# Half of each expert's down product as three rounded products, in a routed feed-forward on one core

## The chip, the cores and the metric

The kernel runs on one core of one Trainium2 chip. The time is device microseconds of one execution. The core's engines run side by side, each with its own program in a fixed order: TensorE (PE: products; PEld: its weight loads), VectorE (DVE), ScalarE (ACT), GpSimd (POOL, here gathers and scatters) and SyncE (SP, the queue of the plain transfers). They meet only at semaphores.

## The reference

Two transformer blocks over 512 tokens of width 1024 in float32. The change lies in the first block's feed-forward: a router picks 8 of 64 experts for each token, and a shared expert serves all.

```python
def moe_ffn(h, w_router, b_router, w_gu, w_down, w_sh_gu, w_sh_down):
    scores = jax.nn.sigmoid((h @ w_router).astype(jnp.float32))
    sel = scores + b_router.astype(jnp.float32)
...
    _, top_e = lax.top_k(sel, TOP_K)
    w = jnp.take_along_axis(scores, top_e, axis=1)
    w = w / jnp.sum(w, axis=-1, keepdims=True) * ROUTED_SCALE
...
    def expert_block(acc, blk):
        tok, wts, e = blk
        out = swiglu(h_pad[tok], w_gu[e], w_down[e])
        return acc.at[tok].add(out * wts[:, None].astype(out.dtype)), None
...
    return acc[:N] + swiglu(h, w_sh_gu, w_sh_down)
```

`swiglu` is `silu(h @ gate) * (h @ up)` times the down weights. An expert's gate and up weights are 1024 x 512 together (2 MB), its down weights 256 x 1024 (1 MB).

## The kernel before

The feed-forward is the function `moe`. Its expert loop takes one expert after the other (`over_experts`, L1551: the first four and the last four written out, the rest in a loop of four bodies), and each engine has its own `body(i, u)` for the expert e = 4i + u. A body mixes the steps of several experts, so that each engine works ahead of the next.

An expert serves up to 128 tokens in its ordinary block. The steps of one expert, in the order of the data:

- `onehot` (DVE, L1996): a table that tells which token sits in which slot, in four pieces. `find` (PE, L2226) multiplies it with the token numbers, `indices` (DVE, L2004) reads the numbers out, and POOL's `gather` (L1690) brings the rows from DRAM.
- `turn` (PE, L2235): the gathered rows are transposed into PSUM. `x_high` (ACT, L1781) copies them to fp32r, a rounded form of float32, and `x_rest` (DVE, L2036) subtracts that from the rows: the sum of both parts is the full number.
- `w_high` (ACT, L1773) and `w_rest` (DVE, L2028) split the gate and up weights likewise, in two halves of 128x2048.
- `gate_up` (PE, L2247 to L2251): for each of eight slices, three fp32r products: high by high, high by rest, rest by high.
- silu (ACT, L1787), `hidden` (DVE, L2042: gate times up), `turn_hidden` (PE, L2258), `copy_hdt` (ACT, L1808: the turned hidden rows out of PSUM).
- `down` (PE, L2269): for each half j of the 1024 columns, two products of 128x512 in plain float32, one for each half k of the 256 hidden columns. A plain float32 product leaves two records of L2269 in the trace.
- `scaled_out` (ACT, L1794) multiplies by the router's weight, and POOL's scatter (L1699) adds the rows into a sum in DRAM.

PE's body for expert e does `gate_up(e)`, `turn(e+1)`, `find(e+3)`, `down(e-1)`, `turn_hidden(e)`. DVE's does `w_rest(e+1)`, `hidden(e)`, `place(e-1)`, `x_rest(e+1)`, `indices(e+3)`, `onehot(e+4)`. ACT's does `w_high(e+1)`, silu, `x_high(e+1)`, `scaled_out(e-1)`, `copy_hdt(e)`.

An expert with more than 128 tokens gets a further block. Before the body of the expert ahead of it, DVE, PE and POOL run `find_further` (`block_ahead`, L1577): DVE makes a table (L2048), PE multiplies (L2286), DVE reads the numbers (L2052 to L2055), POOL gathers. In the expert's own body PE turns these rows in two halves (`further_turn`, L2298); the second half waits until `indices(e+3)` is done, since it uses that step's bank. `further` (DVE, L2060) splits the further rows, and their gate/up and down products (L2309 on) follow.

The down weights have two slots of 1 MB (`dnslot`), the gate/up weights four of 2 MB. SP refills a down slot when the down product two experts back is done (L1644), a gate/up slot when a product has begun (L1641). The residual X is four tiles of 128x1024; while the experts run it lies untouched in the core's memory. At the end of the loop SP brings the scattered sums back (L1655) and the first weight units of the next block (L1658), which that block's first step on ACT waits for (L2610).

## Time and profile before

| | |
|---|---|
| three runs | 2159.59, 2160.59, 2163.52 us (median 2160.59) |
| profiled execution: span, first to last instruction | 2159.3 us |
| mean granted TensorE clock over the span | 0.988 |
| busy: PE, DVE, ACT, POOL | 2064.3, 1225.8, 964.7, 243.5 us |
| expert loop | about 574 to 1295 us of the span |

The page gives no time of the profiled execution beyond its span. The busy times say which engine is nearly always at work; what a change in one stage is worth is read from that stage's windows and from the waits in its timeline. In a timeline, a row is a start, a duration, the engine, the line, the operation with its output and input, and how many instructions are merged in it; in brackets stands the idle time of the engine before it, and what ended it. A row that merges several lasts from the first one's start to the last one's end.

### The profile page before, as it was taken

How to read it: one execution, taken by the hardware profiler on the slowest of the kernel's cores; microseconds unless marked ns; L12 is line 12 of the kernel's file. 1: busy time of each engine (PE TensorE's matmuls, PEld its weight loads, DVE VectorE, ACT ScalarE, POOL GpSimd, SP SyncE). 2: the span in 40 equal slices, each digit the busy share in tenths (PEclk: the TensorE clock that was granted, in tenths of full speed). 3: DMA queues.
4: the chain of work that ended last, by engine and by line, in shares of the span. 5: the costliest groups of instructions: out<-in, count | busy, mean ns of one | idle time of the engine just before them, and what ended most of it. 6: DMA issues, size and time to landing. Idle time of an engine off the chain costs nothing.

```text
span 2159.3 us, 32847 instructions
## 1 busy us (share of the span) xinstructions
PE 2064.3 (96%) x12130; PEld 1676.7 (78%) x12131; DVE 1225.8 (57%) x2038; ACT 964.7 (45%) x1349; POOL 243.5 (11%) x217
## 2 busy tenths in 40 slices
PE   7998979999999899999989999999999999999998
PEld 3787977889766566777666666998988898899898
DVE  3858578446766547667756656456652344423433
ACT  4337375233366456666656654335332224312322
POOL 0004023000222222222223220000000000000000
PEclk9999999999999999999999999999999999999999
DMA  9831111263689779999989974211122223222221
GB/s 354 288 114 44 56 59 60 81 258 125 268 309 333 251 231 348 339 359 362 364 282 343 370 254 175 95 62 57 59 79 89 87 79 111 95 98 97 82 95 59
DMA packets 76667, 392.52 MB, mean 182 GB/s; under 512 B 16321, under 2 KB 32833, under 8 KB 46049
## 3 DMA queue, kind: packets, MB, share of 16 engines
q1 hardware_dynamic: 57506, 357.33, 44.5%
q0 software_dynamic: 19008, 33.22, 6.2%
q8 instruction: 87, 1.43, 0.3%
q14 instruction: 66, 0.54, 0.1%
HBM read 384.03 MB, written 42.48 MB: 198 GB/s over the span
## 4 chain that ended last, share of the span: by engine, by line
PE 66%; DVE 4%; ACT 2%; issue 2%; DMA 2%; SPq 0%; DVEq 0%; POOLq 0%; ACTq 0%
PE bank L3330 16%; PE bank L2269 9%; PE bank L2247 5%; PE bank L2251 5%; PE bank L2250 5%; PE bank L3013 3%; PE bank L3014 3%; PE bank L3015 3%; PE bank L2999 2%; PE bank L2998 2%; PE bank L3000 2%; PE bank L2235 2%; PE bank L2203 1%; DMA ffn_sums<-moe_work 1%; DVE moe_gu_rest L2028 1%
## 5 line engine op out<-in xcount | busy, mean ns | idle before, releaser
L2615 DVE TENSOR_TENSOR b_w_rest<-ring,b_w_high 128x2048 fp32r<-128x2048 f32 x63 | 144.4, 2292 | 182.0 <-ACT b_w_high L2610 181.6
L2269 PE MATMUL bank<-moe_work 128*128 128x512 f32 x512 | 237.5, 605 | 0.0
L2247 PE MATMUL bank<-moe_gu_high,moe_x_high 128*128 128x512 f32 x512 | 208.6, 407 | 15.4 <-issue 9.0
L2028 DVE TENSOR_TENSOR moe_gu_rest<-moe_work,moe_gu_high 128x2048 fp32r<-128x2048 f32 x64 | 143.8, 2289 | 114.3 <-ACT moe_gu_high L1773 114.2
L2028 DVE TENSOR_TENSOR moe_gu_rest<-ring,moe_gu_high 128x2048 fp32r<-128x2048 f32 x64 | 143.8, 2289 | 105.9 <-ACT moe_gu_high L1773 105.9
L2251 PE MATMUL bank<-moe_gu_high,moe_x_rest 128*128 128x512 f32 x512 | 202.5, 395 | 0.0
L2250 PE MATMUL bank<-moe_gu_rest,moe_x_high 128*128 128x512 f32 x512 | 202.0, 395 | 0.0
L2610 ACT ACTIVATE b_w_high<-ring 128x2048 fp32r<-128x2048 f32 x63 | 120.5, 1912 | 176.7 <-PE bank L3330 126.8
L3014 PE MATMUL bank<-b_w_rest,b_h_high 128*128 128x256 f32 x608 | 173.1, 285 | 0.0
L2269 PEld LDWEIGHTS bank<-moe_work 128*128 128x128 f32 x512 | 92.4, 191 | 89.9 <-issue 89.5
L3013 PE MATMUL bank<-b_w_high,b_h_high 128*128 128x256 f32 x544 | 157.3, 289 | 2.2 <-DVE b_h_rest L2645 1.1
L3015 PE MATMUL bank<-b_w_high,b_h_rest 128*128 128x256 f32 x544 | 155.0, 285 | 0.0
L1794 ACT ACTIVATE moe_work<-bank,moe_work 128x512 f32<-128x512 f32 x124 | 78.6, 685 | 158.2 <-PE bank L2269 147.5
L3330 PE MATMUL bank<-b_w_high,hidden_high 128*128 128x256 f32 x512 | 144.9, 283 | 0.0
L3330 PE MATMUL bank<-b_w_rest,hidden_high 128*128 128x256 f32 x512 | 144.6, 283 | 0.0
L3330 PE MATMUL bank<-b_w_high,hidden_rest 128*128 128x256 f32 x512 | 143.5, 280 | 0.0
L2247 PEld LDWEIGHTS bank<-moe_gu_high,moe_x_high 128*128 128x128 f32 x512 | 97.0, 189 | 36.8 <-issue 14.5
L1773 ACT ACTIVATE moe_gu_high<-ring 128x2048 fp32r<-128x2048 f32 x64 | 119.3, 1922 | 7.1 <-PE bank L2247 7.1
L1773 ACT ACTIVATE moe_gu_high<-moe_work 128x2048 fp32r<-128x2048 f32 x64 | 119.2, 1919 | 6.5 <-PE bank L2247 6.5
L1690 POOL DMA_INDIRECT moe_work<-h_rows,moe_work x64 | 71.9, 1123 | 408.6 <-DVE moe_work L2008 398.5
L3014 PEld LDWEIGHTS bank<-b_w_rest,b_h_high 128*128 128x128 f32 x608 | 116.1, 191 | 0.2
L2251 PEld LDWEIGHTS bank<-moe_gu_high,moe_x_rest 128*128 128x128 f32 x512 | 96.9, 189 | 23.2
(509 smaller groups left out, 4968.0 us busy)
## 6 DMA issues: line engine op xcount, KB each, us to landing
ring<-in_stream_dram SPq DMA_DIRECT2D x105, 1024.0 KB, 4.9
moe_work<-in_experts_dram SPq DMA_DIRECT2D x32, 2048.0 KB, 12.2
moe_work<-in_experts_dram SPq DMA_DIRECT2D x64, 1024.0 KB, 7.2
ring<-in_experts_dram SPq DMA_DIRECT2D x32, 2048.0 KB, 13.7
X<-in_stream_dram SPq DMA_DIRECT2D x16, 512.0 KB, 7.8
mixer_work<-in_stream_dram SPq DMA_DIRECT2D x16, 512.0 KB, 6.5
X<-in_x_dram SPq DMA_DIRECT2D x8, 512.0 KB, 8.7
ffn_sums<-mixer_work SPq DMA_DIRECT2D x8, 512.0 KB, 5.5
```

What stands on the lines that cost most here:

```text
L1773: nc.scalar.activation(WH[o % 2][h], guslot[o % 4][:, HALF * h:HALF * (h + 1)], ACT.Copy).then_inc(s["w_high"], 1)
L2028: v.tensor_tensor(WL[o % 4][h], guslot[o % 4][:, HALF * h:HALF * (h + 1)], WH[o % 2][h], ALU.subtract).then_inc(s["w_rest"], 1)
L2247: first = mm(banks[2][:, :], xh[:, k, :], wh[h][:, c], start=(k == 0), stop=False)
L2250: mm(banks[2][:, :], xh[:, k, :], wl[h][:, c], start=False, stop=False)
L2251: last = mm(banks[2][:, :], xl[:, k, :], wh[h][:, c], start=False, stop=(k == KD - 1))
L2269: product = mm(banks[bank + j][:, :], HDT[o % 2][:, k, :], w[:, k, 512 * j:512 * (j + 1)], start=(k == 0), stop=(k == 1))
L2610: nc.scalar.activation(high_at(u), raw(u), ACT.Copy).then_inc(s["w_high"], 1)
L2615: nc.vector.tensor_tensor(WL[u % FEED], raw(u), high_at(u), ALU.subtract).then_inc(s["w_rest"], 1)
L3013: mm(out, HH[:, k, at], high[:, k, :], start=(k == 0), stop=False)
L3014: mm(out, HH[:, k, at], rest[:, k, :], start=False, stop=False)
L3015: last = mm(out, HL[:, k, at], high[:, k, :], start=False, stop=(k == KD - 1))
L3330: ins = mm(bank, a, b, start=(first and i == 0), stop=(final and i == 2))
```

## The change

The second half (k = 1) of each down product becomes three fp32r products; the first half stays plain.

- `copy_hdt` is two copies of 128x128, the second half of the turned hidden rows to fp32r (HDTH) and the first half as it is (HDT). `hdt_rest` (DVE) subtracts HDTH from the rows in PSUM.
- `dn_high` (ACT) copies the second half of the expert's down weights, 128x1024, to fp32r (DH), and `dn_rest` (DVE) subtracts it, in place in the slot (DL).
- One of the two DH buffers takes the place of X's last tile. So SP stores that tile to a new place in DRAM ahead of the feed-forward's weight loads, and loads it back after the next-to-last down product, ahead of the next block's first weight unit. DVE's first step of the router and ACT's first `dn_high` wait for the store, and the last mix into X for the load.
- `w_rest` is called once per half: the first half stands where both stood, the second behind `x_rest`.
- `onehot` is one operation of 128x512 in place of four of 128x128.
- `turn_hidden` and `down_ready` wait for the new steps' counts. The further blocks' down product is done the same way.

```diff
             a = ROWS["b_router"][0]
-            sp.dma_start(BR, rows[0:1, a:a + NE].to_broadcast([P, NE])).then_inc(s["row_in"], 16)
+            sp.dma_start(BR, rows[0:1, a:a + NE].to_broadcast([P, NE])).then_inc(s["rows_moved"], 16)
+            sp.dma_start(dram["last_rows"][:, :], X[:, NT - 1, :]).then_inc(s["rows_moved"], 16)
             sp.dma_start(unit(LOADU[1]), stream[LOADU[1]]).then_inc(s_unit[1], 16)
...
             sp.wait_ge(s["dn_done"], NE - 1)
+            sp.wait_ge(s["rows_moved"], 32)
+            sp.dma_start(X[:, NT - 1, :], dram["last_rows"][:, :]).then_inc(s["rows_moved"], 16)
             unit_in(0)
...
                 after(act, "dn_done", i, o - 2, 1)
-                nc.scalar.activation(HDT[o % 2], grid(banks[3][:, 0:256], 2), ACT.Copy).then_inc(s["hdt_ready"], 1)
+                nc.scalar.activation(HDTH[o % 2], banks[3][:, P:2 * P], ACT.Copy).then_inc(s["down_highs"], 1)
+                nc.scalar.activation(HDT[o % 2], banks[3][:, 0:P], ACT.Copy).then_inc(s["down_highs"], 1)
+            def dn_high(i, o):
+                act.wait_ge(s_dn[o % 2], 16 * (o // 2 + 1) + 32 * i)
+                after(act, "dn_done", i, o - 2, 1)
+                if isinstance(i, int) and 4 * i + o == 0:
+                    act.wait_ge(s["rows_moved"], 32)
+                nc.scalar.activation(DH[o % 2], dnslot[o % 2][:, D:2 * D], ACT.Copy).then_inc(s["down_highs"], 1)
...
                     x_high(i, u + 1)
+                dn_high(i, u)
                 woven_block(act, i, u, done, first_further, later_further, ordinary)
...
             link(last)
-            dve.wait_ge(s["row_in"], 16)
+            dve.wait_ge(s["rows_moved"], 32)
             dve.wait_ge(s["scores_ready"], 1)
...
                 after(dve, "idx_done", i, o - 2, 1)
-                for t in range(NT):
-                    last = v.tensor_scalar(ONEHOT[o % 2][:, t, :], DEALT, PM[:, t, index(i, o)], None, ALU.is_equal)
-                last.then_inc(s["onehot"], 1)
+                v.tensor_tensor(ONEHOT[o % 2], DEALT.rearrange("p (a q) -> p a q", a=1).to_broadcast([P, NT, P]),
+                                PM[:, :, index(i, o)].to_broadcast([P, NT, P]), ALU.is_equal).then_inc(s["onehot"], 1)
...
-            def w_rest(i, o):
-                for h in range(2):
-                    after(dve, "w_high", i, o, 1 + h, 2)
-                    v.tensor_tensor(WL[o % 4][h], guslot[o % 4][:, HALF * h:HALF * (h + 1)], WH[o % 2][h],
-                                    ALU.subtract).then_inc(s["w_rest"], 1)
+            def w_rest(i, o, h):
+                after(dve, "w_high", i, o, 1 + h, 2)
+                v.tensor_tensor(WL[o % 4][h], guslot[o % 4][:, HALF * h:HALF * (h + 1)], WH[o % 2][h],
+                                ALU.subtract).then_inc(s["w_rest"], 1)
+            def dn_rest(i, o):
+                after(dve, "down_highs", i, o, 1, 3)
+                v.tensor_tensor(DL[o % 2], dnslot[o % 2][:, D:2 * D], DH[o % 2], ALU.subtract).then_inc(s["down_rests"], 1)
+            def hdt_rest(i, o):
+                after(dve, "down_highs", i, o, 3, 3)
+                v.tensor_tensor(HDTL[o % 2], banks[3][:, P:2 * P], HDTH[o % 2], ALU.subtract).then_inc(s["down_rests"], 1)
...
                 v.tensor_tensor(HIDX, SGX, banks[7][:, 256:512], ALU.mult).then_inc(s["x_hid"], 1)
+                dve.wait_ge(s["x_he"], 2 * n + 2)
+                v.tensor_tensor(HDTXL, banks[7][:, P:2 * P], HDTXH, ALU.subtract).then_inc(s["x_hid"], 1)
...
                 if exists(i, u + 1):
-                    w_rest(i, u + 1)
+                    w_rest(i, u + 1, 0)
                 hidden(i, u)
...
                     x_rest(i, u + 1)
+                    w_rest(i, u + 1, 1)
                 if exists(i, u + 3):
                     indices(i, u + 3)
+                dn_rest(i, u)
                 if exists(i, u + 4):
...
                 more_blocks(dve, i, u, done, find_further, further)
+                hdt_rest(i, u)
...
             weighted(3)
+            dve.wait_ge(s["rows_moved"], 48)
             mixed(3)
...
                 after(pe, "hid_ready", i, o, 1)
-                after(pe, "hdt_ready", i, o - 1, 1)
+                after(pe, "down_highs", i, o - 1, 3, 3)
+                after(pe, "down_rests", i, o - 1, 2, 2)
                 for k in range(2):
...
             def down_ready(i, o, bank=4):
-                after(pe, "hdt_ready", i, o, 1)
+                after(pe, "down_highs", i, o, 3, 3)
+                after(pe, "down_rests", i, o, 2, 2)
                 if bank == 4:
...
+            def down_products(bank, j, k, o, plain, high, rest):
+                c = slice(512 * j, 512 * (j + 1))
+                if k == 0:
+                    return mm(bank[:, :], plain, dnslot[o % 2][:, c], start=True, stop=False)
+                mm(bank[:, :], high, DH[o % 2][:, c], start=False, stop=False)
+                mm(bank[:, :], high, DL[o % 2][:, c], start=False, stop=False)
+                return mm(bank[:, :], rest, DH[o % 2][:, c], start=False, stop=True)
             def down_part(i, o, j, k, bank=4):
-                w = dnslot[o % 2].rearrange("p (k c) -> p k c", k=2)
-                product = mm(banks[bank + j][:, :], HDT[o % 2][:, k, :], w[:, k, 512 * j:512 * (j + 1)],
-                             start=(k == 0), stop=(k == 1))
+                product = down_products(banks[bank + j], j, k, o, HDT[o % 2], HDTH[o % 2], HDTL[o % 2])
                 if (j, k) == (1, 1):
...
             def further_turn_hidden(n):
-                pe.wait_ge(s["x_hid"], n + 1)
+                pe.wait_ge(s["x_hid"], 2 * n + 1)
                 for k in range(2):
...
             def further_down(i, u, n):
-                pe.wait_ge(s["x_he"], n + 1)
+                pe.wait_ge(s["x_he"], 2 * n + 2)
+                pe.wait_ge(s["x_hid"], 2 * n + 2)
+                after(pe, "down_rests", i, u, 1, 2)
                 pe.wait_ge(s_dn[u % 2], 16 * (u // 2 + 1) + 32 * i)
-                w = dnslot[u % 2].rearrange("p (k c) -> p k c", k=2)
                 for j in range(2):
                     for k in range(2):
-                        last = mm(banks[6 + j][:, :], HDTX[:, k, :], w[:, k, 512 * j:512 * (j + 1)],
-                                  start=(k == 0), stop=(k == 1))
+                        last = down_products(banks[6 + j], j, k, u, HDTX, HDTXH, HDTXL)
                     last.then_inc(s["x_dn"], 1)
```

How the order moves, first on DVE, in the loop's body for an expert with an odd number (names of tiles as in the list above; `moe_work` is the common working tile, `bank` a PSUM bank, `ring` and `moe_work` hold the raw weights). Before:

```order
L2028 TENSOR_TENSOR moe_gu_rest_5531<-ring,moe_gu_high_5523 128x2048
L2028 TENSOR_TENSOR moe_gu_rest_5532<-ring,moe_gu_high_5524 128x2048
L2042 TENSOR_TENSOR moe_work<-moe_work,bank 128x256
L2020 COPY moe_work<-moe_work 128x1
L2021 TENSOR_SCALAR moe_work<-moe_work 128x1
L2036 TENSOR_TENSOR moe_x_rest_5521<-bank,moe_x_high_5519 128x512 x2
L2007 TENSOR_REDUCE moe_work<-bank 128x2
L2008 TENSOR_SCALAR moe_work<-moe_work 128x1
L1999 TENSOR_SCALAR onehot_5538<-dealt_slots,moe_work 128x128 x4
```

and in the change:

```order
L2047 TENSOR_TENSOR moe_gu_rest_5531<-ring,moe_gu_high_5523 128x2048
L2071 TENSOR_TENSOR moe_work<-moe_work,bank 128x256
L2040 COPY moe_work<-moe_work 128x1
L2041 TENSOR_SCALAR moe_work<-moe_work 128x1
L2065 TENSOR_TENSOR moe_x_rest_5521<-bank,moe_x_high_5519 128x512 x2
L2047 TENSOR_TENSOR moe_gu_rest_5532<-ring,moe_gu_high_5524 128x2048
L2027 TENSOR_REDUCE moe_work<-bank 128x2
L2028 TENSOR_SCALAR moe_work<-moe_work 128x1
L2053 TENSOR_TENSOR moe_down_rest_5547<-moe_work,moe_down_high_5545 128x1024
L2019 TENSOR_TENSOR onehot_5538<-dealt_slots,moe_work 128x512
```

The second weight rest has moved behind `hidden`, `place` and `x_rest`, ahead of the indices; `dn_rest` stands between indices and one-hot. At the end of the same body, behind the branch round the further block, and where the next body's search for further rows begins:

```order
L1596 UNCONDITIONAL_BRANCH
L2058 TENSOR_TENSOR moe_hidden_rest_5543<-bank,moe_hidden_high_5541 128x128
L1587 TENSOR_LOAD moe_work
L1588 COMPARE_AND_BRANCH
L1589 ISA
L2077 TENSOR_SCALAR onehot_further<-dealt_slots,moe_work 128x128 x4
```

`hdt_rest` is new there: it stands ahead of the table for further rows (L2077, before L2048). On PE the ordinary down product was

```order
L2269 MATMUL bank<-moe_work 128x512 x4
L2258 MATMUL bank<-const_52,moe_work 128x128 x2
```

and is now

```order
L2309 MATMUL bank<-moe_work 128x512
L2310 MATMUL bank<-moe_down_high_5544,moe_hidden_high_5540 128x512
L2311 MATMUL bank<-moe_down_rest_5546,moe_hidden_high_5540 128x512
L2312 MATMUL bank<-moe_down_high_5544,moe_hidden_rest_5542 128x512
L2309 MATMUL bank<-moe_work 128x512
L2310 MATMUL bank<-moe_down_high_5544,moe_hidden_high_5540 128x512
L2311 MATMUL bank<-moe_down_rest_5546,moe_hidden_high_5540 128x512
L2312 MATMUL bank<-moe_down_high_5544,moe_hidden_rest_5542 128x512
L2295 MATMUL bank<-const_52,moe_work 128x128 x2
```

so four plain products have become two plain and six fp32r ones, with `turn_hidden` behind them as before.

## Rows read from the trace of the kernel before

**Rows 1.** The page: the chain that ended last, its shares by line.
```profile
PE bank L3330 16%; PE bank L2269 9%; PE bank L2247 5%; PE bank L2251 5%; PE bank L2250 5%; PE bank L3013 3%; PE bank L3014 3%; PE bank L3015 3%; PE bank L2999 2%; PE bank L2998 2%; PE bank L3000 2%; PE bank L2235 2%; PE bank L2203 1%; DMA ffn_sums<-moe_work 1%; DVE moe_gu_rest L2028 1%
```

**Rows 2.** Windows: length, busy PE, PEld, DVE, ACT, POOL, clock, DMA, GB/s.
```profile
894.00:1093.00 199.00, 196.41 (x883) 137.52 (x882) 138.37 (x261) 127.28 (x155) 51.09 (x39) 1.00 1.00 360
...
1160.00:1260.00 100.00, 100.00 (x451) 70.22 (x450) 70.10 (x125) 64.75 (x78) 28.06 (x20) 1.00 1.01 367
...
5.00:25.00 20.00, 18.35 (x79) 7.00 (x80) 1.91 (x6) 0.78 (x1) 0.00 (x0) 1.00 1.02 419
729.50:737.00 7.50, 7.41 (x26) 5.90 (x27) 4.50 (x2) 3.71 (x2) 2.60 (x2) 0.77 1.02 419
```

**Rows 3.** Timeline of PE through one expert of the loop.
```profile
904.92 0.48 PE L2247 MATMUL bank<-moe_gu_high,moe_x_high 128*128 128x512 f32 x1
...
908.51 0.40 PE L2247 MATMUL bank<-moe_gu_high,moe_x_high 128*128 128x512 f32 x1
...
909.20 0.39 PE L2247 MATMUL bank<-moe_gu_high,moe_x_high 128*128 128x512 f32 x1
...
910.59 1.03 PE L2235 MATMUL bank<-const,moe_work 128*128 128x128 f32 x8
...
915.22 0.48 PE L2247 MATMUL bank<-moe_gu_high,moe_x_high 128*128 128x512 f32 x1
```

**Rows 4.** Timelines of DVE, ACT and POOL through the same expert.
```profile
908.45 4.49 DVE L2028 TENSOR_TENSOR moe_gu_rest<-moe_work,moe_gu_high 128x2048 fp32r<-128x2048 f32 x2 [3.09 <-ACT moe_gu_high L1773]
912.86 0.42 DVE L2042 TENSOR_TENSOR moe_work<-moe_work,bank 128x256 f32<-128x256 f32 x1
...
913.32 1.28 DVE L2036 TENSOR_TENSOR moe_x_rest<-bank,moe_x_high 128x512 fp32r<-128x512 f32 x2
...
914.77 0.86 DVE L1999 TENSOR_SCALAR onehot<-dealt_slots,moe_work 128x128 bf16<-128x128 f32 x4
...
906.23 0.39 ACT L1808 ACTIVATE moe_work<-bank 128x256 f32<-128x256 f32 x1
...
910.79 0.38 ACT L1787 ACTIVATE moe_work<-bank 128x256 f32<-128x256 f32 x1 [0.56 <-PE bank L2251]
911.66 1.08 ACT L1781 ACTIVATE moe_x_high<-bank 128x512 fp32r<-128x512 f32 x2 [0.49 <-PE bank L2235]
...
915.83 1.06 POOL L1690 DMA_INDIRECT moe_work<-h_rows,moe_work  x1 [6.53 <-DVE moe_work L2008]
```

**Rows 5.** DMA issues from 1160 to 1260: count, KB each, median us to landing.
```profile
moe_work<-in_experts_dram SPq DMA_DIRECT2D x9, 1024.0 KB, 8.4
...
moe_work<-h_rows,moe_work POOLq DMA_INDIRECT x10, 11.4
```

**Rows 6.** Timeline of the search for the further rows of expert 47.
```profile
1090.30 1.12 DVE L2048 TENSOR_SCALAR onehot_further<-dealt_slots,moe_work 128x128 bf16<-128x128 f32 x4
...
1092.75 0.47 PE L2247 MATMUL bank<-moe_gu_high,moe_x_high 128*128 128x512 f32 x1 [1.01 <-DVE adarow L2055]
```

**Rows 7.** Timelines of the further blocks of experts 14 (first row) and 47.
```profile
738.58 1.29 DVE L2036 TENSOR_TENSOR moe_x_rest<-bank,moe_x_high 128x512 fp32r<-128x512 f32 x2 [0.61 <-ACT moe_x_high L1781]
...
1113.04 0.66 PE L2298 MATMUL bank<-const,HT 128*128 128x128 f32 x4 [2.74 <-DVE moe_work L2008]
...
1113.53 1.88 PE L2269 MATMUL bank<-moe_work 128*128 128x512 f32 x4
...
1115.25 0.38 PE L2258 MATMUL bank<-const,moe_work 128*128 128x128 f32 x2
```

**Rows 8.** Timelines at the loop's end and start; in the middle, a DMA issue.
```profile
1302.77 1.91 ACT L2610 ACTIVATE b_w_high<-ring 128x2048 fp32r<-128x2048 f32 x1 [4.12 <-DMA ring<-in_stream_dram]
...
ffn_sums<-mixer_work SPq DMA_DIRECT2D x8, 512.0 KB, 5.5
...
545.63 0.42 DVE L1946 TENSOR_TENSOR moe_work<-moe_work 128x256 f32<-128x256 f32 x1
...
557.06 0.55 PE L2214 MATMUL bank<-moe_work,const 128*128 128x64 f32 x4
```

More of the change, by code:

```diff
@@ L178, in program @@
             "sums": [nc.dram_tensor(f"ffn_sums{k}", [TOK, D], F32) for k in range(2)],
+            "last_rows": nc.dram_tensor("residual_last_tile", [P, D], F32),
         }
@@ L1471, in moe @@
     PM = take(4 * 68).rearrange("p (t e) -> p t e", t=4)
-    DEALT = mem["place"]("dealt_slots", AT_WORK + WORK_MOE + 2624, P)[:, :]
+    DEALT = mem["place"]("dealt_slots", AT_WORK + WORK_MOE + 1584, P)[:, :]
     EXACT = AT_WORK + WORK_MOE
     R = mem["place"]("selected", EXACT, 4 * 68 * NSEL, BF16)[:, :].rearrange("p (t e c) -> p t e c", t=4, c=NSEL)
-    ONEHOT = [grid(mem["place"](f"onehot{k}", EXACT + 1088 + 512 * k, 512, BF16)[:, :], 4) for k in range(2)]
-    ONEHOTX = grid(mem["place"]("onehot_further", EXACT + 2112, 512, BF16)[:, :], 4)
+    ONEHOT = [grid(mem["place"](f"onehot{k}", EXACT + 816 + 256 * k, 512, BF16)[:, :], 4) for k in range(2)]
+    ONEHOTX = grid(mem["place"]("onehot_further", EXACT + 1328, 512, BF16)[:, :], 4)
     CNT = take(NE).bitcast(I32)
-    SG, HID, HDT = take(256), take(256), [grid(take(256), 2) for _ in range(2)]
+    SG, HID, HDT = take(256), take(256), [take(P) for _ in range(2)]
+    HDT_AT = at[0]
+    take(256)
+    HDTH = [exact(f"hidden_high{k}", AT_WORK + HDT_AT + P * k, P) for k in range(2)]
+    HDTL = [exact(f"hidden_rest{k}", AT_WORK + WORK + P * k, P) for k in range(2)]
+    DH = [exact(f"down_high{k}", o, D) for k, o in enumerate((AT_X + (NT - 1) * D, EXACT + 1712))]
+    DL = [exact(f"down_rest{k}", AT_WORK + 2 * GU + DN * k + D, D) for k in range(2)]
     TOKI, ROWI = take(4).bitcast(I32), take(4).bitcast(I32)
@@ L1502, in moe @@
     HIDX = EXR[:, 516:772]
-    SGX, HDTX = EXR[:, 0:256], grid(EXR[:, 256:512], 2)
+    SGX, HDTX = EXR[:, 0:256], EXR[:, 256:384]
+    HDTXH, HDTXL = (exact(f"hidden_further_{n}", AT_ADAROW + o, P) for n, o in (("high", 384), ("rest", 776)))
     IDXX, WCX = [EXR[:, 512 + k:513 + k].bitcast(I32) for k in range(2)], [EXR[:, 514 + k:515 + k] for k in range(2)]
@@ L1819, in further_hidden @@
                 act.wait_ge(s["x_ht"], n + 1)
-                nc.scalar.activation(HDTX, grid(banks[7][:, 0:256], 2), ACT.Copy).then_inc(s["x_he"], 1)
+                nc.scalar.activation(HDTXH, banks[7][:, P:2 * P], ACT.Copy).then_inc(s["x_he"], 1)
+                nc.scalar.activation(HDTX, banks[7][:, 0:P], ACT.Copy).then_inc(s["x_he"], 1)
             def further_out(u, n):
@@ L2101, in _ @@
             shared_hidden(0)
-            w_rest(0, 0)
+            w_rest(0, 0, 0)
+            w_rest(0, 0, 1)
             shared_hidden(1)
```

4 lines of the change are left out of this document (2 added, 2 removed).

## The prediction

> **What bounds the kernel now.** Times below count from the span's start, and "+x" is x us after the first gate/up product of the expert in hand. I read the chain of waits first: the reader is to see that two thirds of the chain that ended last is TensorE's, and that the down product, line 2269, is the expert loop's largest share of it [rows 1]. The windows come next. From 894 to 1093 us and from 1160 to 1260 us PE is busy 99 and 100% of the time, DVE 70% and ACT 65%; but the DMA engines are busy there too, share 1.00 and 1.01, at 360 and 367 GB/s [rows 2]. So in the loop two things stand at their limit side by side, and a saving on PE counts only as far as the transfers follow. The sum below goes against the profiled execution's span, 2159.3 us; the median of the runs, 2160.6, is 1.3 above it, and I add the sum to the median.
>
> The timeline of one expert gives the period: 904.92 to 915.22, 10.3 us [rows 3]. Engines' programs run in a fixed order, so what I need is where each step stands in it. DVE: both rests of the gate/up weights from +3.5 to +8.0, `hidden` +7.9, the rests of the gathered rows +8.4 to +9.7, indices, then the one-hot table, which ends at +10.7 [rows 4]. ACT: the copy of the turned hidden rows +1.3, silu ends +6.25, the splits of the gathered rows +6.7 to +7.8 [rows 4].
>
> **The change, part by part.**
>
> (1) The products. A plain product of 128x512 costs 0.86 us: two of them (four records) from 1113.53 to 1115.25 [rows 7]. The three fp32r products that replace each second one have the form of gate/up's, of which three take 0.69: 908.51 to 909.20 [rows 3]. Two are replaced in each down product: 2 x (0.86 - 0.69) = 0.33 us with the unrounded pitches. Each of 64 experts has one such product, and the three with more than 128 tokens (14, 15 and 47, by the trace's three further blocks) a second one. In six periods something other than PE's work decides (2 and 3 below); in the other 58 PE has no idle time. **-19.1**.
>
> (2) DVE's longer body, where PE waits for its end. Before an expert with over 128 tokens, DVE makes the table for its further rows after its whole body, and PE stands still until the indices are found: the table starts at 1090.30, 0.16 after the one-hot's end, and PE's next gate/up waits 1.01 for the last step [rows 6]. Now `hidden` can run when silu is done, +6.3 to +6.7; `place` to +7.0; the rests of the rows, held by ACT's split, +7.35 to +8.6; the second weight rest 2.25, to +10.85; indices to +11.2; `dn_rest` (128x1024, priced as two of the 128x512 at 1.28 for two, or half a 128x2048, 1.12: 1.2) to +12.4; the one-hot as one 128x512 (0.64 by the same row, where four pieces took 0.86) to +13.0; `hdt_rest`, 0.2, to +13.2. The copy that it waits for is done at about +12, so it adds only itself. Against +10.7 the find starts 2.4 later, three times, and these periods get nothing of (1): **+7.2**.
>
> (3) The further blocks. PE's second half of the turn there waits for the indices: 2.74 idle at expert 47 [rows 7]. The second weight rest now stands ahead of the indices. At 14, DVE waited for ACT's split before the rests of the rows (0.61 idle), so these come no earlier and all 2.3 go onto the indices; I take 15 like it. At 47 DVE was late, so the rests of the rows come earlier and the indices are 1.3 late; then `dn_rest` and the one-hot stand before the further rows' rests, which makes 1.5. With 2.4, 2.4, 1.5, and six down products of 0.33 saved in these periods: **+4.3**. Nothing hides (2) and (3), since PE is what waits.
>
> (4) The clock. From 729.5 to 737, just after such a find, the granted clock was 0.77 in the mean [rows 2], part of it at 1.2 GHz, the rest at 2.4; that is 7.5 x 0.23 = 1.7 us lost. The finds' idle times get longer. After the find of 47 there was no such stretch, so I count one more: **+1.7**, bounds 0 and 5.1 (three).
>
> (5) The parked tile. 512 KB at 419 GB/s [rows 2] are 1.25 us, twice. At the end the load goes ahead of the first weight unit of the next block, for which ACT waits 4.12 us there [rows 8]: it costs its whole length, 1.3 (bounds 0 and 2). At the start DVE's biased scores, at 545.63, wait for the store, which takes 5.5 from issue to landing: some 1.4 late, with DVE's whole routing chain behind them. PE comes to its first product with the mask at 557.06 without idle, so the mask was there and has cover; bounds 0 and 1.4, and I take 0.3. **+1.6**.
>
> (6) The transfers. With (1) the period would be 9.95 us and the rate in the loop 367 x 10.28/9.95 = 379 GB/s. Nothing in the loop shows that rate over a long stretch; 419 is shown, but for plain loads alone [rows 2]. In the two full stretches (299 us, 29 periods x 0.33) at most 9.6 can be lost. Some slip is free. The down weights land 8.4 after their issue [rows 5], near +8.6; `dn_high` wants them at +7.8, so ACT already waits about 0.8 there, but `dn_rest`'s turn comes at +11.2, and with a copy of 1.06 (two halves of 1.08 [rows 4]) a landing at +10.1 costs DVE nothing, and about 1 us more stays within DVE's idle time. That is 2.5 us in each stretch that PE doesn't see: 9.6 - 2 x 2.5 = **+4.6**, bounds 0 and 9.6.
>
> Free by this reading: ACT's added 1.3 (65% busy, 7.9 of 9.95 us then), DVE's added 1.2 (8.5 of 9.95). Their cover is thin on DVE: its body ends at +13.2, and its next weight rest starts 3.5 into the next period, at +13.5. Each tenth more than 0.3 is passed on to the next `hidden`, which has 0.5. The second weight rest now comes at +10.85, after the next gate/up has begun (+9.95), but its second half only wants it 2.8 later.
>
> Sum: -19.1 + 7.2 + 4.3 + 1.7 + 1.6 + 4.6 = +0.3. **2161 us, no change.** (About 0.2%, 4.3 us, is what a measurement of this kernel can tell from none.)
>
> The Trainium skill's page "DMA: Bandwidth & Descriptors", section "Specifications", speaks against the change more strongly: between HBM and SBUF it puts the limit of one core at about 358 GB/s, under which no period here could get shorter. The trace shows 360 and 367 over long stretches and 419 for plain loads, so it doesn't bear that limit out; by it the sum would lose all of (6)'s 9.6, an estimate of 2166; the first rival has its chance.
>
> **Rivals.**
> - *Slower: the transfers bind wholly.* 1.00 of DMA share at 360 is already the wall, no period in the full stretches gets shorter, and 9.6 instead of 4.6 is lost: +5.0. Indices come 1.3 later too: a gather issued at 915.83 lands 11.4 later, 927.2, and its turn is some three periods after the index, at 910.59 + 2 x 10.3 = 931.2; 4.0 us of slack become 2.0, and a late gather lets PE idle, with a clock stretch like (4) behind it. Two of these, +3.4. Time 2169. For it: the shares of 1.00 and 1.01. Against: 419 elsewhere. It decides from the point where the gather or the down weights land 2 us later than now.
> - *Faster: the transfers follow and the clock stays.* (6) and (4) are 0: -6.3, 2154.6. For it: the find of 47 left the clock alone. Against: the shares again.
> - *Faster by much:* DVE's body costs PE nothing either, since idle time on DVE takes it up: without (2), (3)'s waits, (4) and (6) it is -19.1 - 2.0 + 1.6, about 2141. Against: PE's waits in [rows 6, 7] name DVE.
> - *It doesn't do what it says:* fp32r products in this place cost what one record lasts, 0.40, not the pitch of 0.23: 1.19 for three, 0.33 more than the plain one, 64 x 2 x 0.33 = +42, above 2200. Against: gate/up's pitch [rows 3].
>
> **How the numbers follow.** The forecast 0.43, its own range 2156 to 2165; slower through the transfers 0.30; faster 0.20; faster by much 0.05; not as it says 0.02. The range, 2150 to 2176, holds the forecast, most of the faster case, and the slower one with (4) at its upper bound; it leaves out about 0.1 to 0.15. Faster by over 0.2% (under 2156.3): 0.17 of the 0.20, all of 0.05, 0.04 of the forecast's, 0.26. Slower (over 2164.9): 0.28 + 0.02 + 0.06 = 0.36. Within: 0.38.
>
> **What would show it.** Right: periods of 9.95 where the DMA share is below 1 and near 10.2 in the full stretches; the find's table 2.4 later against its expert's start; the wait of [rows 7] longer by 1.3 to 2.4; ACT's wait at the ring load near 5.4; rates near 380. Wrong: periods of 10.3 with PE idle before the turn or the down product (transfers), DVE idle shrinking to nothing before the weight rests (its chain has become the bound), three down products pitched over 0.25, or new stretches of low clock elsewhere.

## The result, and the profile after

Ten runs of each: the changed kernel 2169.53 us in the median (2166.19 to 2174.84), the kernel before 2165.53 (2155.68 to 2169.31). The ratio is 1.0038, 95% interval 1.0022 to 1.0054: slower by 0.4%, some 8 us (5 to 12 by the interval; the two medians lie 4.0 apart). The forecast was no change, 2161, within 2150 to 2176. The range held; "no change" did not, and one term of the sum was far off. The runs of one and the same kernel lie up to 14 us apart, so kernels are compared below by their ratio to the kernel before, run beside them on the same chip.

The profiled executions' spans are 2159.3 before and 2164.4 after. The stretch between the first gate/up product of expert 0 and that of expert 63, called the loop below, grew by 6.6 us; the rest became 1.5 shorter. First windows of the kernel before (length, busy PE, PEld, DVE, ACT, POOL, clock, DMA share, GB/s): the loop, and its three stretches at 1.2 GHz.

```profile
574.43:1282.95 708.52, 683.07 (x3020) 476.06 (x3021) 459.94 (x844) 425.33 (x517) 177.13 (x129) 0.99 0.89 317
617.10:620.50 3.40, 3.32 (x8) 2.67 (x9) 0.57 (x1) 2.51 (x2) 0.82 (x1) 0.50 1.05 332
729.75:733.15 3.40, 3.40 (x9) 2.62 (x9) 0.90 (x1) 2.84 (x2) 2.60 (x2) 0.50 1.05 421
763.90:767.30 3.40, 3.40 (x6) 1.33 (x5) 1.56 (x4) 0.60 (x1) 0.74 (x1) 0.50 0.01 2
```

The same of the changed kernel: the loop, a full stretch as in [rows 2], and the seven stretches at 1.2 GHz.

```profile
573.80:1288.95 715.15, 673.27 (x3151) 507.01 (x3151) 539.55 (x783) 488.14 (x645) 239.49 (x129) 0.97 0.87 314
...
900.00:1060.00 160.00, 160.00 (x773) 121.78 (x772) 136.66 (x194) 123.76 (x161) 68.24 (x33) 1.00 1.01 368
711.30:718.10 6.80, 4.33 (x13) 3.45 (x14) 2.65 (x10) 2.91 (x2) 3.24 (x3) 0.50 0.94 331
728.40:735.20 6.80, 4.22 (x13) 3.33 (x14) 3.03 (x10) 3.09 (x2) 3.43 (x3) 0.50 0.64 230
745.40:748.80 3.40, 3.40 (x9) 2.30 (x8) 1.76 (x3) 0.62 (x3) 0.86 (x1) 0.51 0.13 30
769.30:776.20 6.90, 4.83 (x13) 3.31 (x14) 4.91 (x7) 0.95 (x4) 2.66 (x2) 0.51 0.28 33
1093.60:1100.40 6.80, 5.99 (x14) 4.77 (x15) 2.51 (x3) 3.71 (x2) 2.63 (x2) 0.50 0.76 269
1117.50:1124.30 6.80, 5.97 (x15) 4.22 (x16) 3.67 (x7) 1.04 (x3) 1.17 (x1) 0.50 0.48 114
...
615.75:619.15 3.40, 3.40 (x8) 2.64 (x9) 0.80 (x1) 2.74 (x2) 1.59 (x1) 0.50 0.82 269
```

These rows split the loop into three parts. PE's idle time is length less busy time. Work at 1.2 GHz takes about twice as long (near 1121 us in the changed kernel the fp32r products of a down product follow each other at 0.43, elsewhere at 0.23), so I take half of the busy time there as the clock's price, an estimate. The rest is PE's work at 2.4 GHz.

| us | before | after | difference |
|---|---|---|---|
| loop | 708.5 | 715.15 | +6.6 |
| PE's work at 2.4 GHz | 678.0 | 657.2 | -20.8 |
| PE idle | 25.45 | 41.9 | +16.4 |
| clock: half of 10.1, half of 32.1 | 5.1 | 16.1 | +11.0 |

So the products gave what they promised, and it was spent on waits and, behind the waits, on the clock. The view of PE's waits in the loop names them (`issue` is a wait for which the profile shows nothing that PE waited for); before (us in total, times, longest):

```profile
PE bank L2247 <- issue: 9.0, 6, 3.1
PE bank L2298 <- DVE moe_work L2008: 6.3, 3, 2.7
PE bank L2286 <- DVE onehot_further L2048: 3.8, 3, 1.6
```

and after (L2343 is the second half of the further turn, L2331 the search for further rows, L2283 gate/up):

```profile
PE bank L2343 <- DVE moe_work L2028: 11.9, 3, 4.0
PE bank L2331 <- DVE onehot_further L2077: 11.8, 3, 4.2
PE bank L2283 <- issue: 9.2, 5, 3.6
...
PE bank L2271 <- DMA moe_work<-h_rows,moe_work: 0.7, 2, 0.5
```

The waits for the indices grew by 5.6, those for the table by 8.0. An ordinary expert after, PE's timeline; against [rows 3]:

```profile
908.25 0.48 PE L2283 MATMUL bank<-moe_gu_high,moe_x_high 128*128 128x512 f32 x1
...
916.05 0.39 PE L2311 MATMUL bank<-moe_down_rest,moe_hidden_high 128*128 128x512 f32 x1
916.28 0.40 PE L2312 MATMUL bank<-moe_down_high,moe_hidden_rest 128*128 128x512 f32 x1
916.51 1.02 PE L2309 MATMUL bank<-moe_work 128*128 128x512 f32 x2
...
918.21 0.48 PE L2283 MATMUL bank<-moe_gu_high,moe_x_high 128*128 128x512 f32 x1
```

The fp32r products follow each other at 0.23, and the period is 9.96. It stays there through the full stretch, where the transfers now run at 368 GB/s over 160 us. On this the Trainium skill's page "DMA: Bandwidth & Descriptors", section "Specifications", gives about 358 for a core, as half of what a memory stack gives two; the row shows 368 for this kernel's one core, so the measurement decides. Last, the search for the further rows of expert 47, against [rows 6], on all engines:

```profile
1089.09 1.06 ACT L1827 ACTIVATE moe_down_high<-moe_work 128x1024 fp32r<-128x1024 f32 x1 [2.59 <-DMA moe_work<-in_experts_dram]
...
1091.32 0.68 DVE L2019 TENSOR_TENSOR onehot<-dealt_slots,moe_work 128x512 bf16<-128x512 f32 x1
1091.35 0.28 ACT L1820 ACTIVATE moe_work<-bank 128x128 f32<-128x128 f32 x1
1091.92 0.28 DVE L2058 TENSOR_TENSOR moe_hidden_rest<-bank,moe_hidden_high 128x128 fp32r<-128x128 f32 x1
1092.21 0.87 DVE L2077 TENSOR_SCALAR onehot_further<-dealt_slots,moe_work 128x128 bf16<-128x128 f32 x4
1093.14 0.25 PE L2331 MATMUL bank<-selected,onehot_further 128*128 x4 [4.24 <-DVE onehot_further L2077]
```

The hidden rows' rest starts right behind the one-hot, without waiting for ACT's copy (done at 1091.63), and the table right behind it. What lateness there is comes from ACT's wait of 2.59 for the down weights, for which DVE's rest of them waited 0.29. PE stands still for 4.24 and then, for DVE's reading, 1.0 more; the stretch at 1.2 GHz begins right there, at 1093.6.

### The profile page after: what moved, and what is told of

Same layout as the page of the kernel before. It is cut to its first block, busy times and chain, and to the rows that moved or that the text cites. A ratio compares the mean times of both kernels' runs of the same rounds, so it can differ in the third digit from the quotient of the medians.

```text
span 2164.4 us, 33313 instructions
## 1 busy us (share of the span) xinstructions
PE 2056.0 (95%) x12264; PEld 1709.9 (79%) x12265; DVE 1310.4 (61%) x1977; ACT 1028.9 (48%) x1480; POOL 305.0 (14%) x217
## 4 chain that ended last, share of the span: by engine, by line
PE 63%; DVE 4%; DMA 4%; issue 2%; ACT 2%; POOLq 0%; SPq 0%; DVEq 0%; ACTq 0%
PE bank L3375 16%; PE bank L2283 5%; PE bank L2286 5%; PE bank L2287 5%; PE bank L2309 4%; PE bank L3058 3%; PE bank L3060 3%; PE bank L3059 3%; PE bank L3043 2%; PE bank L3044 2%; PE bank L3045 2%; PE bank L2271 2%; DMA moe_work<-h_rows,moe_work 1%; PE bank L2312 1%; PE bank L2310 1%
## 5 line engine op out<-in xcount | busy, mean ns | idle before, releaser
L2283 PE MATMUL bank<-moe_gu_high,moe_x_high 128*128 128x512 f32 x512 | 210.7, 412 | 17.2 <-issue 9.2
L1710 POOL DMA_INDIRECT ffn_sums<-moe_work x62 | 157.2, 2536 | 89.0 <-issue 48.9
L2309 PE MATMUL bank<-moe_work 128*128 128x512 f32 x256 | 137.5, 619 | 2.1 <-issue 2.1
L1701 POOL DMA_INDIRECT moe_work<-h_rows,moe_work x64 | 80.0, 1249 | 358.0 <-DVE moe_work L2028 347.6
L2283 PEld LDWEIGHTS bank<-moe_gu_high,moe_x_high 128*128 128x128 f32 x512 | 98.2, 192 | 40.1 <-issue 17.4
L2286 PEld LDWEIGHTS bank<-moe_gu_rest,moe_x_high 128*128 128x128 f32 x512 | 98.3, 192 | 20.0
```

The lines of the kernel that those rows point to most:

```text
L1710: nc.gpsimd.indirect_dma_start(out=dram["sums"][o % 2][:, :], out_offset=bass.IndirectOffsetOnAxis(ap=ROWI[:, o % 4:o % 4 + 1].bitcast(U32 ...
L2283: first = mm(banks[2][:, :], xh[:, k, :], wh[h][:, c], start=(k == 0), stop=False)
L2286: mm(banks[2][:, :], xh[:, k, :], wl[h][:, c], start=False, stop=False)
L2309: return mm(bank[:, :], plain, dnslot[o % 2][:, c], start=True, stop=False)
```

## The experiments

My theory: DVE's new order makes PE wait longer at six places (three searches, three further blocks), and each such wait brings a stretch of low clock. The rivals: the transfers take the gain; the early `hidden`, for which the second weight rest was moved, is needed; the low clock has nothing to do with PE's waits. In the table, from the views of windows and waits over each profiled loop: its length, PE's idle time, in it the waits for the table, the indices and PE's own instructions (`issue`, ahead of gate/up), and the clock's price, reckoned as above. All but the ratio comes from one execution each, and e8 shows below how far two executions of one loop can lie apart.

| run | ratio to before (95%) | loop | idle | table | indices | instr. | clock |
|---|---|---|---|---|---|---|---|
| before | 1 | 708.5 | 25.5 | 3.8 | 6.3 | 9.0 | 5.1 |
| change | 1.0038 (1.0022, 1.0054) | 715.2 | 41.9 | 11.8 | 11.9 | 9.2 | 16.1 |
| e1 | 1.0022 (1.0005, 1.0039) | 718.6 | 40.2 | 11.0 | 6.2 | 10.9 | 18.7 |
| e3 | 0.9981 (0.9966, 0.9996) | 702.4 | 32.9 | 6.0 | 6.2 | 10.4 | 9.5 |
| e4 | one run | 710.1 | 38.0 | 11.3 | 11.9 | 7.3 | 15.4 |
| e6 | 0.9943 (0.9920, 0.9965) | 693.9 | 27.5 | 4.1 | 5.3 | 6.0 | 8.0 |
| e7 | one run | 694.8 | 26.9 | 2.7 | 5.3 | 2.4 | 9.7 |
| e8 | one run | 712.9 | 25.4 | 3.7 | 6.3 | 8.6 | 9.7 |
| e9 | 0.9984 (0.9972, 0.9996) | 704.3 | 33.2 | 12.6 | 11.9 | 2.4 | 14.9 |
| e10 | 0.9960 (0.9944, 0.9977) | 696.6 | 15.9 | 3.4 | 1.6 | 3.7 | 1.5 |
| e11 | 0.9876 (0.9859, 0.9894) | 678.1 | 11.7 | 1.2 | none | 2.7 | 0 |

**e1: both weight rests ahead of hidden again.**

```diff
                 if exists(i, u + 1):
                     w_rest(i, u + 1, 0)
+                    w_rest(i, u + 1, 1)
                 hidden(i, u)
...
                     x_rest(i, u + 1)
-                    w_rest(i, u + 1, 1)
```

> The changed kernel with one thing undone: both halves of the gate/up rests stand before hidden again. Theory (the place of DVE's steps sets the length of PE's waits, and these waits bring the low clock): DVE's body ends near +12.2 instead of +13.2, so the three waits for the table of further rows fall from 11.8 to about 8.5 us together, the three waits for the indices in the further blocks from 11.9 to about 6.5; stretches of low clock between 700 and 1130 us from six to two to four. Time 8 to 15 us under the change, ratio to the kernel before about 0.998. Rival (hidden has to come early): ordinary periods grow from 9.96 to 10.1 or more, and the time stays at the change's or rises.

The waits for the indices came back to 6.2, as expected. The rest of the theory did not hold: the table's waits only fell to 11.0, the stretches of low clock between 700 and 1130 us stayed six, and new waits came:

```profile
PE bank L2331 <- DVE onehot_further L2077: 11.0, 3, 5.0
PE bank L2283 <- issue: 10.9, 6, 4.1
PE bank L2283 <- DVE moe_x_rest L2065: 6.8, 9, 1.6
```

PE waited for the rests of the gathered rows in nine places (three in the change, 3.2 us together), five of them between 970 and 1084 in the full stretch. My reading of the trace: late down weights hold ACT (26.5 us between 960 and 1090), ACT holds both weight rests, and these now stand ahead of `hidden`; no run tests it alone. By it the second rest's move isn't idle: it keeps late transfers away from `hidden`, and costs in the further blocks. The ratio, 1.0022, lies at the lower end of the change's interval: no clear gain.

**e2 and e5: PE kept busy in the six waits.** The diff is e2's; e5 has four plain products, `mm(banks[7][:, :], ident, mem["const1"][:, 256:768])` (bank 4 in the second place), instead of each 28 transposes:

```diff
                 p = u % 2
+                for f in range(28):
+                    nc.tensor.transpose(banks[7][:, P * (f % 2 + 2):P * (f % 2 + 3)], ident, ident)
                 pe.wait_ge(sx["x_p"][p], n + 1)
...
                     if h:
+                        after(pe, "out_act", i, u - 2, 2, 2)
+                        for f in range(28):
+                            nc.tensor.transpose(banks[4][:, P * (f % 4):P * (f % 4 + 1)], ident, ident)
                         after(pe, "idx_ready", i, u + 3 if exists(i, u + 3) else NE - 1 - 4 * i, 1)
```

> The changed kernel with 28 transposes of a constant (3.6 us of PE at 0.13 each, into banks that are free then) ahead of each of the three waits for the table of further rows and of the three for the indices in the further blocks; no wait is taken away. Theory (PE's idle time brings the low clock): the waits still end when DVE is done, but the stretches of low clock between 700 and 1130 us, six in the change, go down to at most one; 8 to 15 us under the change, ratio to before about 0.998. Rival (the low clock has another cause, or is only the shadow of the waits): as many stretches, and the time within 3 us of the change, ratio 1.004.

> The changed kernel with four plain products of a constant (128x512, 0.86 us each, 3.4 together) ahead of each of the same six waits, eight instructions per body where e2 had 56; no wait is taken away. In e2 PE waited 177 us for its own instructions, so it said nothing on the clock. Theory (PE's idle time brings the low clock): the stretches of low clock between 700 and 1130 us go from six, 32 us of busy PE in the loop, to two or fewer, under 18 us; the waits end as before; 5 to 12 us under the change, ratio to before about 1.000. Rival (the low clock comes at these places whatever PE does): six stretches, ratio 1.004. Should waits for instructions grow again, the count of stretches at the six waits still tells.

Both failed as tests of the clock: 2487 us (ratio 1.15) and 2349 (1.086). PE's waits without a visible cause grew, and I take them for waits for its own instructions, since they move with the length of its program (e9 below as well); e5's waits in the loop:

```profile
PE bank L2283 <- issue: 113.3, 19, 10.2
```

against 9.2 in the change. The fillers run in five bodies of 64, but they lengthen the program of all. They stand twice in each body, since the blocks for over 256 tokens have the same two waits: 16 products per body in e5 and 112 transposes in e2, not the eight and 56 of the expectation. The view of transfers bears the reading out: between 574 and 1290 us DMA queue 8, one of two that carry instructions, moved 15 packets of some 16 KB in the change, 108 in e5 and 125 in e2. Even so e5 has no stretch at 1.2 GHz at the six waits; its stretches lie at PE's waits for instructions, of 2.0 us and more.

**e9 and e10: the same with a shorter program.** PE's blocks for experts with over 256 tokens, which these inputs don't have, are left out of its program (the body of `later_further`); e10 adds e5's fillers.

> The changed kernel, where PE's program leaves out the blocks for an expert with over 256 tokens (some 50 products per body; these inputs have no such expert, so nothing that runs is left out). A control for e10, and a look at what e2 and e5 met: there the added instructions made PE wait for instructions, 177 and 115 us. Theory (PE's loop has a length up to which it costs nothing, and the change is under it): waits for instructions 7 to 11 us as in the change (9.2), time within 3 us of it. Rival (the change's longer program already pays): these waits under 6 us, 3 us or more off.

> e9 with the four plain products of e5 ahead of each of the six waits. PE's program is now shorter than the change's, so the waits for instructions should be e9's. Theory (PE's idle time brings the low clock): idle time at the six waits falls from some 24 to under 5 us as the fillers run in it, the waits end when they did, and the stretches of low clock between 700 and 1130 us go from six to at most two; 5 to 12 us under e9. Rival (the low clock comes there whatever PE does): as many stretches and the time of e9 within 2 us.

e9 first; the wait at expert 47's search and the instruction waits:

```profile
PE bank L2331 <- DVE onehot_further L2077: 12.6, 3, 5.0
PE bank L2343 <- DVE moe_work L2028: 11.9, 3, 4.0
...
PE bank L2283 <- issue: 2.4, 3, 0.9
```

Here the rival was right: waits for instructions 2.4 instead of 9.2, and 0.54% under the change by the two ratios. The kernel before has such waits too (9.0), so they aren't what made the change slower; what it would gain from a shorter program was not run. e9's stretches at 1.2 GHz:

```profile
708.40:715.20 6.80, 4.64 (x14) 3.62 (x15) 2.61 (x10) 3.19 (x2) 2.93 (x3) 0.50 0.87 324
725.45:732.25 6.80, 4.33 (x14) 3.40 (x15) 3.04 (x10) 3.20 (x2) 3.32 (x3) 0.50 0.62 225
742.55:745.90 3.35, 3.35 (x10) 2.47 (x9) 1.61 (x3) 0.47 (x3) 0.72 (x1) 0.50 0.12 31
766.40:773.20 6.80, 4.79 (x13) 3.27 (x14) 4.85 (x7) 0.85 (x4) 2.74 (x2) 0.50 0.27 33
1087.30:1097.50 10.20, 6.47 (x19) 5.12 (x20) 5.33 (x11) 4.93 (x6) 4.12 (x3) 0.50 0.77 283
1114.60:1121.40 6.80, 6.11 (x16) 4.29 (x17) 3.54 (x7) 1.04 (x3) 1.17 (x1) 0.50 0.47 113
```

Then e10, its loop and its one stretch at 1.2 GHz:

```profile
572.63:1269.19 696.56, 680.68 (x3199) 506.23 (x3199) 539.25 (x783) 486.94 (x645) 235.43 (x129) 1.00 0.90 322
1080.30:1083.70 3.40, 3.06 (x7) 2.48 (x8) 0.26 (x1) 2.20 (x2) 2.41 (x2) 0.50 0.44 104
```

Where e9 has six stretches in its loop, at the same six places as the change, e10 has one, at expert 47's search, where the fillers left 2.7 us of idle. By the ratios e10 is 0.24% under e9, some 5 us; the medians differ by 8.1. Waits and work alone gave it nothing: at the six waits PE's idle time fell by 19.5 us (24.5 to 5.0), and the fillers are 20.6 us of work (six times four products of 0.86). What it gets for that is the clock, whose price in the loop fell from 14.9 to 1.5. This is what the theory asked for, and it excludes that the low clock comes whatever PE does.

**e3 and e6: DVE's order.** e3 is e1 with both down rests behind the search; e6 moves the second weight rest there as well. e6 against the change, on DVE:

```diff
+            def down_rests(i, o):
+                count = dve.value_load(CNT[0:1, index(i, o)])
+                with dve.If(count <= P):
+                    dn_rest(i, o)
+                hdt_rest(i, o)
...
                     block_ahead(dve, i, u + 1, done, find_further)
+                if exists(i, u - 1):
+                    w_rest(i, u, 1)
+                    down_rests(i, u - 1)
                 if exists(i, u + 1):
                     w_rest(i, u + 1, 0)
...
                     x_rest(i, u + 1)
-                    w_rest(i, u + 1, 1)
                 if exists(i, u + 3):
                     indices(i, u + 3)
-                dn_rest(i, u)
...
                 more_blocks(dve, i, u, done, find_further, further)
-                hdt_rest(i, u)
+                if isinstance(i, int) and (i, u) == (LAST, 3):
+                    down_rests(i, u)
```

In a further block `dn_rest` stands behind the further rows' rests.

> As e1, and the down weights' rest and the hidden rows' rest move behind the search for further rows (into DVE's next body, ahead of its weight rests; in a further block the down weights' rest comes after the further rows' rests). Theory (what was lost is DVE's order alone): the waits for the table return to 3.8 us or less together, those for the indices to about 6.5, at most two stretches of low clock between 700 and 1130, ordinary periods 9.96 as in the change. 17 to 22 us under the change, ratio to before 0.992 (0.988 to 0.996). Rival (the transfers hold the loop once the waits are gone): new waits for gathers or down weights, ratio 0.998 or more.

> As e3, and the second half of the gate/up rests moves too: not ahead of hidden (e3) and not ahead of the indices (the change), but behind the search for further rows, first in DVE's next body. Theory (DVE's place for the indices and the table sets PE's waits): indices at +9.0 and the one-hot done at +9.7, ahead of the kernel before (+10.7), so the waits for the table fall to 3 us or less together (11.8 in the change, 6.0 in e3), those for the indices to 4.5 or less (11.9, 6.2), and late down weights hold hidden no more; ratio to before 0.992 to 0.996. Rival (the transfers hold it, whatever DVE's order): waits for gathers and gate/up rests grow, ratio 0.998 as e3.

e3 gained 12 of the 17 to 22 us, and four stretches at 1.2 GHz are left between 700 and 1130 us, where I had set at most two. Expert 47's search still waited 3.19 us, and there the transfers show:

```profile
1083.19 1.06 ACT L1827 ACTIVATE moe_down_high<-moe_work 128x1024 fp32r<-128x1024 f32 x1 [2.62 <-DMA moe_work<-in_experts_dram]
...
1086.06 0.25 PE L2341 MATMUL bank<-selected,onehot_further 128*128 x4 [3.19 <-DVE onehot_further L2077]
```

e6 takes `hidden` out of that chain and came out as expected, 0.9943: faster than the kernel before by 0.6%, than the change by 0.95%. Its loop:

```profile
571.97:1265.91 693.94, 666.46 (x3150) 501.15 (x3151) 542.62 (x788) 489.35 (x645) 200.29 (x129) 0.99 0.90 324
```

The waits for the table and the indices, 4.1 and 5.3, stayed a little over the 3 and 4.5 that I had set, and a part of the rival came: PE waits 7.2 us for the weight rests, 1.7 in the change.

```profile
PE bank L2293 <- DVE moe_gu_rest L2047: 7.2, 5, 2.8
```

**e4 and e7: less to transfer.** From the third to the 62nd expert only the second half of the down weights is loaded, in the change (e4) and in e6 (e7):

```diff
-                    sp.dma_start(dnslot[u % 2], experts[index(i, u - 2), :, GU:].rearrange("a p c -> (a p) c")).then_inc(
+                    sp.dma_start(dnslot[u % 2][:, D:2 * D], experts[index(i, u - 2), :, GU + D:].rearrange("a p c -> (a p) c")).then_inc(
```

> The changed kernel, where from the third expert on (to the 62nd) only the second half of the down weights is loaded, so 0.5 MB of some 3.8 MB per expert is left out; the first half keeps what the first experts left there. Theory (the few waits in the full stretches are the transfers): the periods of experts 44 and 58 return from 11.4 and 10.9 to 9.96, ACT's wait of 2.6 for the down weights near 1088 goes, and so does most of PE's wait of 3.35 at 1269; 3 to 6 us under the change, with the waits at the searches and in the further blocks as they were. Rival (these waits are of another kind): they stay, and the time is the change's within 2 us.

> e6 with half of each down load left out, as in e4 (the first half of the down weights from the third to the 62nd expert keeps what the first ones left). What lies between this and e6 is what the transfers cost e6. Theory: 3 to 6 us of PE's waits and stretches go, nearly all after 950 us; loop under 695 us. Rival (e6 has nothing left to lose to the transfers): within 2 us of e6.

e4's loop, and the 160 us of the full stretch:

```profile
572.03:1282.10 710.07, 672.07 (x3150) 507.18 (x3151) 539.77 (x783) 488.12 (x645) 253.61 (x129) 0.97 0.80 272
...
900.00:1060.00 160.00, 160.00 (x773) 121.96 (x773) 136.37 (x195) 122.84 (x162) 68.93 (x33) 1.00 0.93 320
```

The loop is 5.1 us shorter than the change's 715.15. The periods of experts 44 and 58 are back at 9.96, 2.4 us together. PE's waits before expert 45's turn and the down product behind it (0.55 and 0.57 in the change, near 1074) are gone, and so are ACT's for the down weights, in the change's loop

```profile
ACT moe_down_high L1827 <- DMA moe_work<-in_experts_dram: 45.8, 26, 3.2
```

while the waits at the six places stayed, 11.3 and 11.9, but for 0.5 at expert 47's search (4.24 to 3.73). PE's wait of 3.35 at 1269 fell to 1.7 only. The rest of the 5.1 is less sure, since the waits for instructions (9.2 to 7.3) and the clock (16.1 to 15.4) fell too, and e8's loop differs from the same loop in the kernel before by 4.3. So the transfers cost the change some 3 us, and about 5 at most; that they kept up at 9.96 until the slots' slack was used up is my reading. e7's loop is 694.8 against e6's 693.9: there the rival was right, and e6 shows no loss to the transfers. Its waits for the weight rests stay with half the down weights left out (10.6 us), so these transfers don't cause them. Both are single runs, 2161.83 and 2145.13 us, and the loops are what I compare.

**e8: the parked tile alone**, on the kernel before.

> The kernel before with the store and the load of the residual's last tile alone, and the waits for them; the buffer it frees is not used. Theory: at the end ACT's wait for the first weight unit grows from 4.1 to about 5.4, at the start PE has no new wait; 1 to 2 us in all. Rival: DVE's wait for the store at the start reaches PE, 1.4 us more before the product with the mask; or nothing is seen at either end.

```profile
1304.23 1.91 ACT L2615 ACTIVATE b_w_high<-ring 128x2048 fp32r<-128x2048 f32 x1 [4.99 <-DMA ring<-in_stream_dram]
```

ACT's wait for the next block's first unit is 4.99 instead of 4.12 [rows 8]: 0.9 at the end. In the change's own trace it is 3.99, no longer than before. At the start e8 has a wait of PE of 1.1 for the first gathered rows, which the change, with the same store, does not have. One run, 2160.84 beside 2161.54 for the kernel before.

e8 shows one thing more. Its loop is that of the kernel before, and its waits at the six places are the same to 0.1 us (0.6 to 2.7). But the loop is 4.3 us longer, all of it the clock: PE fell to 1.2 GHz at four of the six places, and at the two others in the trace of the kernel before.

```profile
712.70:716.10 3.40, 2.98 (x7) 2.43 (x8) 0.17 (x1) 2.11 (x2) 2.38 (x2) 0.51 0.98 345
736.60:740.00 3.40, 3.40 (x7) 1.36 (x6) 1.30 (x3) 0.57 (x1) 1.04 (x1) 0.50 0.12 30
1088.20:1095.00 6.80, 6.06 (x14) 4.84 (x15) 3.39 (x4) 3.71 (x2) 2.62 (x2) 0.50 0.98 366
1112.10:1115.50 3.40, 3.40 (x8) 1.85 (x9) 1.90 (x6) 0.60 (x1) 1.04 (x1) 0.50 0.75 194
```

So after waits of this length the clock falls in one execution and not in another. After the longer ones of the change, e4 and e9 (3.7 to 5.0 us, without the 1.0 that follows at the searches) it fell each time, 18 of 18.

**e11: the three together**, e6 with e9's shorter program, one filler ahead of each table and two ahead of each wait for indices.

> e6 (rests behind the search), with PE's program short as in e9, and with one plain product of a constant ahead of each wait for the table and two ahead of each wait for the indices. Theory (three separate losses: DVE's order, the low clock behind PE's waits, waits for instructions): they add up, e6's 0.994 less 0.3% for the clock that is left there (16 us of busy PE) and 0.2 to 0.4% for instructions: ratio to before 0.988 to 0.991, one stretch of low clock or none in the loop. Rival (the transfers bind once the loop is this short): new waits for gathers or gate/up rests after 950 us, ratio 0.994.

```profile
570.73:1248.83 678.10, 666.37 (x3169) 498.58 (x3169) 541.18 (x784) 487.77 (x645) 203.88 (x129) 1.00 0.92 332
```

0.9876, a little better than the sum, and no stretch at 1.2 GHz in the loop. It beats both kernels, the one before by 1.2%; how much of that the shorter program and the fillers would give the kernel before was not run. It leaves PE's blocks for over 256 tokens out and so serves these inputs; e6, at 0.9943, keeps them.

## Why the prediction was right and wrong

- (1), -19.1 and 3 more in the six places: PE's work fell by 20.8 of 22. Right, period 9.96 for a forecast of 9.95.
- (2), the searches: waits +8.0 for a forecast of 7.2 and the 1.0 of saved work that they swallow. Right. ACT's copy of the hidden rows cost nothing there, as I had it; the 0.3 that DVE waited at expert 47 was for `dn_high`, late by the down weights.
- (3), the further blocks: waits +5.6, forecast 6.3. Right.
- (4), the clock: **the step that failed.** I counted one more stretch, +1.7, with an upper bound of 5.1 for three; it was +11.0, and +6.4 against e8's loop. I had read from expert 47's search, where 2.6 us of wait had left the clock alone, that longer waits mostly would too. That was one execution: in e8 the same wait at the same place is followed by 6.8 us at 1.2 GHz. At all six places, with waits of 3.7 to 4.2 us now (and 1.0 more at the searches), PE fell to 1.2 GHz; at four of them it had not in the trace of the kernel before, with 1.6 to 2.7 us. e10 shows the cause: with the waits filled five of six stretches go, and 5 to 8 us with them. The Trainium skill's page "TensorE: Matmul & The Clock Gate", section "HAM oscillation — how this bites in real kernels", has the same mechanism, PE falling to half rate in the waits between its bursts; the trace agrees, six of six. It spoke against this change, and I had weighed a page on the transfers instead. The other runs agree as well: the mean granted clock is 0.978 to 0.983 in the change's ten runs and 0.980 to 0.991 in the runs of the kernel before beside the experiments, whose time goes with it (2155.1 us at 0.991 and 0.988, 2169.5 at 0.980 and 0.982).
- (5), the tile: too high. In e8 0.9 at the end where I had 1.3, in the change's own trace nothing (3.99 beside 4.12), and nothing at the start, where I had 0.3.
- (6), the transfers: e4 puts them between 3 and 5.1 for a forecast of 4.6, and the way fits: most periods unhurt, then a few waits (experts 44 and 58). The rate near 380 came too (380 from 1160 to 1260 us). The first rival, transfers that hold every period of the full stretch, is excluded by the periods of 9.96 there.

My terms for the loop give -1.3, the loop measured +6.6. The clock's +9.3 over its term is more than all of that difference; the other misses take 1.4 back. (Against e8's loop, 712.9, the same holds: +2.3, and the clock +4.7 over its term.) The range held since (4)'s bound and the slower rival's two clock stretches stood in it. That the median is the slower rival's 2169 is luck: its transfers did not come, and the kernel before, too, took 5 us more in these ten runs (2165.5) than in the three that the forecast went from (2160.6).

What stays open: from which length on PE's program brings waits like e5's 113 us; I only tried it longer and shorter. And what decides whether a wait of 0.6 to 2.7 us is followed by the low clock.

## What to carry to other kernels

A step put ahead of something that TensorE waits for costs twice: the wait, and the low clock behind it. Count a long wait of TensorE (here 3.7 us and more, 18 of 18) as a stretch at half speed as well, a shorter one as a chance of it that a single trace doesn't settle, and look for work that can wait on the far side of the wait (e6), before looking for faster products. A saving spread over 60 periods can be lost in six places that the averages don't show.

## What was not expected of the hardware

- PE's waits for its own instructions. With the program shortened they fell from 9.2 to 2.4 us in the loop; with 16 products more in each body they rose to 113, with 112 transposes to 165, though these ran in few bodies.
- Transfers of the loop's mix ran at 368 GB/s over 160 us with a DMA share of 1.01, and at 380 over 100 us with 1.02; before, shares of 1.00 and 1.01 had gone with 360 and 367. A share near 1.00 was no wall.
- The same wait of PE, in the same loop, was followed by 1.2 GHz in one execution and not in another (e8 and the kernel before, 0.6 to 2.7 us).
